# Cross-attention values in three fp32r passes, their operands split on ScalarE and GpSimd

### Which function is being tuned?

```python
def rmsnorm(x, g):
    xf = x.astype(jnp.float32)
    y = xf * lax.rsqrt(jnp.mean(xf * xf, axis=-1, keepdims=True) + EPS)
    return (y * g.astype(jnp.float32)).astype(x.dtype)
...
    h = rmsnorm(x, norm_pre_mix[l])      # x: 1024 tokens x 1024
    z = h @ w_in[l]
...
    mem_n = rmsnorm(mem, mem_norm_g[l])  # mem: 256 tokens x 1024
    xa = cross_attention(h, mem_n, xa_wq[l], xa_wkv[l], xa_wo[l])
...
    k, v = jnp.split(mem_n @ wkv, 2, axis=-1)   # inside cross_attention
```

### What was edited?

The value products become three fp32r passes of 512 columns. ScalarE rounds the gained memory rows (`mem_hi`) and the value weights, GpSimd subtracts (`mem_lo` and the low weights). The split weights lie in the rows of `h_hi` and `h_lo` that later hold the normed x, so the copy of row t into `h_hi` waits for value tile t. ScalarE writes the finished values twice, rounded and in full, and GpSimd subtracts; VectorE no longer does. The squares of x get eight rows instead of two, and one square and one sum go with each key tile. The weights of key tiles 6 and 7 get places of their own, and their loads no longer wait for a slot. The gain of the memory norm is a small input that is loaded first; the large table of parameters is loaded later. Transfers and VectorE's later sums wait on the new counts.

```diff
-        xsq = at("xsq", HT + 14 * ROW, [P, 2, T])
+        xsq = at("xsq", HT + KB * ROW, [P, KB, T])
+        kv_early = at("kv_early", HT + 6 * ROW, [P, 2, KB, P])
...
-        mem_sq = at("mem_sq", ARENA + 14 * ROW, [P, KB, M])
+        mem_sq = at("mem_sq", HT, [P, KB, M])
+        mem_hi = at("mem_hi", ARENA + 14 * ROW, [P, KB, M], F32R)
+        mem_lo = at("mem_lo", ARENA + 8 * ROW, [P, KB, M], F32R)
+        v_t = at("v_t", ARENA + 10 * ROW, [P, MT, D])
...
         def kv_slot(n):
 
+            if n in (6, 7):
+                return kv_early[:, n - 6]
             r = n % KV_RING
             return w_kv[:, KV_SLOT[r]] if r < 4 else w_raw[:, r - 4]
...
-            def values_tile(n):
-                group, pair = (n - KB) // 4, n % 4
-                kv_weights_in(n)
+            def values_tile(i):
+                group, pair = i // 4, i % 4
+                pe.wait_ge(value_split, PIECES + i + 1)
                 for mt in range(MT):
-                    if n in (KB, KB + 4):
+                    rows, out = slice(mt * P, (mt + 1) * P), ps[mt][:, group * HALF:(group + 1) * HALF]
+                    if pair == 0:
                         pe.wait_ge(evac[mt], KB // 2 - 1 + group)
                     for k in range(2):
-                        mm = nc.tensor.matmul(ps[mt][:, group * HALF:(group + 1) * HALF],
-                                              mem_g[:, 2 * pair + k, mt * P:(mt + 1) * P],
-                                              kv_slot(n)[:, 4 * k:4 * k + 4].rearrange("p a n -> p (a n)"),
-                                              start=pair == 0 and k == 0, stop=pair == 3 and k == 1)
+                        b, cols = 2 * pair + k, slice(k * HALF, (k + 1) * HALF)
+                        mm = mm3(out, mem_hi[:, b, rows], mem_lo[:, b, rows], h_hi[:, i, cols], h_lo[:, i, cols], b == 0, b == KB - 1)
                 mm.then_inc(mm_done, 1)
...
-            done(negated(G_MEM))
+            dve.wait_ge(gain_in, 16)
+            done(v.tensor_scalar(der[:, NEG + NEG_GAINS.index(G_MEM)], der[:, MEM_GAIN], -1.0, None, ALU.mult))
...
+            def first_squares():
+
+                dve.wait_ge(mem_sq_done, PIECES + 2)
+                add(x_acc[:], xsq[:, 0], xsq[:, 1]).then_inc(xacc_done, 2)
...
             def square_sums(k):
-                dve.wait_ge(xsq_done, k + 1)
-                if k == 0:
-                    ins = v.tensor_copy(x_acc[:], xsq[:, 0])
-                else:
-                    dve.wait_ge(xacc_done, k)
-                    ins = add(x_acc[:], x_acc[:], xsq[:, k % 2])
-                ins.then_inc(xacc_done, 1)
-
-            keys_scaled(0)
+
+                dve.wait_ge(mem_sq_done, PIECES + k + 1)
+                dve.wait_ge(xacc_done, k)
+                add(x_acc[:], x_acc[:], xsq[:, k]).then_inc(xacc_done, 1)
+
             for n in range(KB):
-                if 1 <= n < 5:
-                    square_sums(2 * n - 2)
-                    square_sums(2 * n - 1)
-                if n + 1 < KB:
-                    keys_scaled(n + 1)
+                keys_scaled(n)
+                if n == 1:
+                    first_squares()
+                elif 1 < n < KB - 1:
+                    square_sums(n)
+                elif n == KB - 1:
+                    token_scales()
                 keys_low(n)
-                if n == 5:
-                    token_scales()
-
-            def values_low(group, mt):
-
-                i = MT * group + mt
-                dve.wait_ge(kv_hi_done, KB + i + 1)
-                cols = slice(group * HALF, (group + 1) * HALF)
-                v.scalar_tensor_tensor(kv_sb[3][:, mt, cols], ps[mt][:, cols], m_rt[:, mt:mt + 1],
-                                       kv_sb[2][:, mt, cols].bitcast(F32), ALU.mult, ALU.subtract).then_inc(evac[mt], 2)
+                if n == KB - 2:
+                    square_sums(KB - 1)
 
...
-                if j == 3:
-                    for mt in range(MT):
-                        values_low(0, mt)
                 for u in range(2):
                     t = 2 * j + u
                     dve.wait_ge(h_hi_done, t + 1)
                     low(h_lo[:, t], x_sb[:, t], h_hi[:, t]).then_inc(h_split, 1)
                 dve.wait_ge(h_split, 2 * j + 2)
-            for mt in range(MT):
-                values_low(1, mt)
-
...
+            dve.wait_ge(value_split, PIECES + VALUES + 4)
             token_sum(2, t_sum[2][:], x_odd[:, :, HALF:], x_even[:, :, HALF:])
             token_sum(3, t4_lo, x_odd[:, :, 0:HALF], t_sum[1][:])
...
+                act.wait_ge(mem_scaled, i + 1)
+                copy(mem_hi[:, 2 * i:2 * i + 2], mem_g[:, 2 * i:2 * i + 2]).then_inc(value_high, 1)
             def square(k):
                 if k % 2 == 0:
                     act.wait_ge(x_piece_in[k // 2], 16)
-                if k >= 2:
-                    act.wait_ge(xacc_done, k - 1)
-                a.activation(xsq[:, k % 2], x_sb[:, k], ACT.Square).then_inc(xsq_done, 1)
-
+                a.activation(xsq[:, k], x_sb[:, k], ACT.Square).then_inc(mem_sq_done, 1)
...
+            def value_weights_high(i):
+
+                n = KB + i
+                r = n % KV_RING
+                act.wait_ge(kv_ring_loaded[r], KV_FIRST[r] + 16 * ((n - 4) // KV_RING + 1 if r > 3 else n // KV_RING))
+                copy(h_hi[:, i], kv_slot(n).rearrange("p k n -> p (k n)")).then_inc(value_high, 1)
+
+            square(0)
+            act.wait_ge(mem_stat, 1)
+            rsqrt(m_r[:], m_acc[:], xa[:, 0:M], 1.0 / D).then_inc(mem_rt, 1)
             for n in range(KB):
-                act.wait_ge(k_scaled, n + 1)
+                act.wait_ge(mem_scaled, PIECES + n + 1)
                 copy(kv_sb[0][:, n], k_t[:, n % 2]).then_inc(kv_hi_done, 1)
-                if 1 <= n < 5:
-                    square(2 * n - 2)
-                    square(2 * n - 1)
-
...
+            def values_out(group):
+
                 act.wait_ge(mem_normed, 1)
+                act.wait_ge(evac[1], KB // 2)
                 act.wait_ge(mm_done, KB + 4 * (group + 1))
                 for mt in range(MT):
                     cols = slice(group * HALF, (group + 1) * HALF)
                     a.activation(kv_sb[2][:, mt, cols], ps[mt][:, cols], ACT.Identity, scale=m_rt[:, mt:mt + 1]).then_inc(kv_hi_done, 1)
-
-            act.wait_ge(x_stat, 1)
+                    a.activation(v_t[:, mt, cols], ps[mt][:, cols], ACT.Identity, scale=m_rt[:, mt:mt + 1]).then_inc(evac[mt], 2)
...
+            act.wait_ge(mem_stat, 2)
             rsqrt(x_r[:], x_acc[:], xb[:], 1.0 / D).then_inc(x_rt, 1)
+            for i in range(2, 6):
+                value_weights_high(i)
             for t in range(KB):
                 act.wait_ge(h_normed, t + 1)
+                act.wait_ge(mm_done, KB + t + 1)
                 copy(h_hi[:, t], x_sb[:, t]).then_inc(h_hi_done, 1)
-                if t == 5:
-                    values_high(0)
-            values_high(1)
+                if t == 1:
+                    for i in range(6, VALUES):
+                        value_weights_high(i)
+                if t == 3:
+                    values_out(0)
+            values_out(1)
+            for mt in range(MT):
+                act.wait_ge(evac[mt], KB)
...
+            def mem_low(i):
+
+                pool.wait_ge(value_high, i + 1)
+                rows = slice(2 * i, 2 * i + 2)
+                nc.gpsimd.tensor_tensor(mem_lo[:, rows], mem_g[:, rows], mem_hi[:, rows].bitcast(F32), ALU.subtract).then_inc(value_split, 1)
+
+            def value_weights_low(i):
+
+                pool.wait_ge(value_high, PIECES + i + 1)
+                pool.wait_ge(xacc_done, max(2, i + 1))
+                nc.gpsimd.tensor_tensor(h_lo[:, i], kv_slot(KB + i).rearrange("p k n -> p (k n)"), h_hi[:, i].bitcast(F32),
+                                        ALU.subtract).then_inc(value_split, 1)
+
+            def values_low(group, mt):
+
+                pool.wait_ge(evac[mt], KB // 2 + 2 * (group + 1))
+                cols = slice(group * HALF, (group + 1) * HALF)
+                nc.gpsimd.tensor_tensor(kv_sb[3][:, mt, cols], v_t[:, mt, cols], kv_sb[2][:, mt, cols].bitcast(F32),
+                                        ALU.subtract).then_inc(value_split, 1)
...
             wo = (N_WO - N_CONF) // 2 - SEVENS
+            for i in range(PIECES):
+                mem_low(i)
+            for i in range(VALUES):
+                value_weights_low(i)
             for u in range(2):
-                split(0, u, 2 * M0 + 2 * u - 2)
+                split(0, u, PIECES + VALUES, value_split)
+            for group in range(2):
+                for mt in range(MT):
+                    values_low(group, mt)
...
             def kv_weights(n):
 
-                if n >= KV_RING:
+                if n >= KB + KV_RING:
+                    sp.wait_ge(value_split, PIECES + n + 1 - KB - KV_RING)
+                elif n >= KB:
                     sp.wait_ge(mm_done, n + 1 - KV_RING)
```

(81 more changed lines are left out.)

### What did one profiled run look like?

How to read it: one execution, slowest core, us unless ns; L and a number is a source line. 1 busy time by engine, 2 the same in 40 slices (tenths; PEclk the granted TensorE clock), 3 DMA queues, 4 the chain that set the end, 5 groups by cost and what they waited for, 6 DMA issues and landing times.

```text
span 2409.9 us, 31480 instructions
## 1 busy us (share of the span) xinstructions
PE 2389.6 (99%) x11815; PEld 1966.9 (82%) x11815; DVE 1684.2 (70%) x1834; ACT 807.6 (34%) x1183; POOL 1268.4 (53%) x948
## 2 busy tenths in 40 slices
PE   9999999999999999999999999999999999999998
PEld 6788888888788888888878888888887888888887
DVE  6889889888988888879765537652896444444464
ACT  4443342455122222221122214253444434342422
POOL 0677773343322223223767766745767666656564
PEclk9999999999999999999999999999999999999999
DMA  7322323111211111124864445522542212131253
GB/s 283 124 95 96 131 113 124 61 61 61 78 44 44 44 44 44 44 89 142 267 214 141 150 140 160 180 97 70 169 137 74 93 62 96 57 101 56 84 176 123
DMA packets 93049, 263.28 MB, mean 109 GB/s; under 512 B 8592, under 2 KB 13968, under 8 KB 91920
## 3 DMA queue, kind: packets, MB, share of 16 engines
q1 hardware_dynamic: 77392, 227.26, 27.2%
q10 hardware_dynamic: 15552, 34.61, 4.1%
HBM read 214.64 MB, written 47.19 MB: 109 GB/s over the span
## 4 chain that ended last, share of the span: by engine, by line
PE 91%; DVE 5%; issue 2%; ACT 1%; DMA 0%; POOL 0%; ACTq 0%; DVEq 0%; SPq 0%
PE ps L532 24%; PE ps L534 24%; PE ps L533 24%; PE xb L534 2%; PE xb L532 2%; PE xb L533 2%; PE xa L532 2%; PE xa L534 2%; PE xa L533 2%; PE ps L625 1%; PE xb L766 1%; DVE hg_qp L1148 1%; PE xb L795 1%; DVE hg_f L1148 1%; PE xb L798 1%
## 5 line engine op out<-in xcount | busy, mean ns | idle before, releaser
L2791 POOL TENSOR_TENSOR small<-small 128x1 f32<-128x1 f32 x176 | 52.9, 301 | 784.8 <-PE ps L534 610.2
L2794 POOL TENSOR_TENSOR w_lo<-w_raw,w_hi 128x1024 fp32r<-128x1024 f32 x176 | 456.5, 2594 | 14.7
L532 PE MATMUL ps<-h_hi,w_hi 128*128 128x512 f32 x928 | 368.1, 397 | 0.2 <-DVE hg_zc L1577 0.2
L534 PE MATMUL ps<-h_hi,w_lo 128*128 128x512 f32 x928 | 362.0, 390 | 0.0
L533 PE MATMUL ps<-h_lo,w_hi 128*128 128x512 f32 x928 | 361.7, 390 | 0.0
L2876 POOL TENSOR_TENSOR m_lo<-m_raw,m_hi 128x512 fp32r<-128x512 f32 x144 | 199.8, 1403 | 146.4 <-ACT m_hi L2184 143.0
L532 PE MATMUL ps<-yb_hi,w_hi 128*128 128x512 f32 x608 | 238.7, 393 | 0.0
L534 PE MATMUL ps<-yb_hi,w_lo 128*128 128x512 f32 x608 | 236.6, 389 | 0.0
L533 PE MATMUL ps<-yb_lo,w_hi 128*128 128x512 f32 x608 | 236.6, 389 | 0.0
L532 PEld LDWEIGHTS ps<-h_hi,w_hi 128*128 128x128 f32 x928 | 174.2, 188 | 37.3 <-issue 0.8
L534 PEld LDWEIGHTS ps<-h_hi,w_lo 128*128 128x128 f32 x928 | 174.2, 188 | 36.9
(11 more groups left out here) (428 smaller groups left out, 5591.2 us busy)
## 6 DMA issues: line engine op xcount, KB each, us to landing
w_raw<-wall SPq DMA_DIRECT2D x230, 512.0 KB, 3.4
m_raw<-wall SPq DMA_DIRECT2D x96, 256.0 KB, 2.7
gst<-gate_d SPq DMA_DIRECT2D x24, 512.0 KB, 4.9
x_d<-xx ACTq DMA_DIRECT2D x16, 512.0 KB, 3.6
raw_odd<-wall SPq DMA_DIRECT2D x14, 512.0 KB, 4.1
x_sb<-xT SPq DMA_DIRECT2D x4, 1024.0 KB, 12.5
w_kv<-wall SPq DMA_DIRECT2D x8, 512.0 KB, 9.3
kv_d<-kv SPq DMA_DIRECT2D x4, 1024.0 KB, 6.6
```

The source lines that it names most:

```text
L532: nc.tensor.matmul(out, wh, xh, start=start, stop=False, skip_group_check=onto)
L534: return nc.tensor.matmul(out, wl, xh, start=False, stop=stop, skip_group_check=onto)
L2791: nc.gpsimd.tensor_tensor(small[:, 13:14], small[:, 12:13], small[:, 12:13], ALU.add)
L2794: nc.gpsimd.tensor_tensor(w_lo[:, u], w_raw[:, u], w_hi[:, u].bitcast(F32), ALU.subtract).then_inc(w_split, 1)
```

### How fast was the old version?

| | |
|---|---|
| median of 3 runs | 2411.95 us (2411.81 to 2411.98) |
| profiled execution | 2411.73 us, span 2409.9 us |
| granted TensorE clock, mean | 0.998 |
| busy: PE / weight load | 2389.6 / 1966.9 us (99% / 82%) |
| busy: DVE / ACT / POOL | 1684.2 / 807.6 / 1268.4 us |
| busy in the first 130 us: PE / DVE / ACT / POOL | 125.15 / 98.03 / 55.70 / 45.62 us |
| chain that ended last, by engine | PE 91%, DVE 5%, issue 2%, ACT 1% |

### What was predicted before the run?

TensorE was taken to bound the kernel; 5.4 us from the values and 3 us from waits made 8.4 us at most, less 2 to 3 us for GpSimd's new work, some 6 us earlier: likeliest 2406 us, range 2403.5 to 2410.5.

### What happened to the run time?

The kernel now needs 0.71% more time.

The changed kernel takes 2429.74 us (median of six runs, 2428.22 to 2430.21), against 2411.97 us for the kernel before on the same chips: 1.0071 times as long, 95% interval 1.0061 to 1.0080. It is 17.8 us slower. The profiled execution took 2428.22 us, its span is 2426.4 us, 16.5 us more than before.

What follows compares the result with a forecast made beforehand.

Steps and rivals of the forecast that it cites:

- Three passes save 5.4 us of TensorE time: Value products on TensorE: 64 records in 27.47 us become 96 passes of 0.23 us, 22 us, so 5.4 us less.
- Two waits before the values go, 3 us: TensorE before the values: waits of 1.33 us for key weights and 1.48 us before the x sum vanish, counted 3 us.
- GpSimd keeps pace with the value tiles: Value-weight split: a GpSimd subtraction takes 2.35 us, about a TensorE tile's 2.75; two of eight ready before the x sum.
- a gain of 6 us: M0's first half on TensorE was to end some 6 us earlier, after the deduction for GpSimd's new work.
- VectorE's low parts stretch, 2 to 3 us off: Normed x for M0: six GpSimd subtractions stretch VectorE's low-part pairs, 4.31 instead of 2.42 us; 2 to 3 us deducted.
- A little for the stores of the values, which wait for four more subtractions: Behind M0's first half: value stores gate ScalarE's next write; slack looked like a few us, a little allowed.
- The strongest way to the other side, about 2430 us, by GpSimd at 6.7 us per subtraction: Six value-weight subtractions from 40 us end at 80, M0 starts near 85 instead of 67 us; chance of slower 0.06.

### Why was the prediction wrong?

**The main cause.** The change kept GpSimd busy for 34.9 us just while VectorE made the normed x, and beside GpSimd's subtractions VectorE's operations take about two to three times as long: a pair of scalings 6.64 instead of 2.48 us, a pair of low parts 6.68 instead of 2.42. VectorE lost 20.3 us there, against 1.7 us in the kernel before; its last row of x was done at 87.7 instead of 67.5 us, and M0 waited. (In the kernel before, M0 began at 66.8 us, took some 0.7 us per row and came to the last row at 72.0 us: some 4.5 us of slack.) With those subtractions cut to 8 columns and every wait left in place, the kernel took 2411.21 us, 18.5 us less than the changed kernel's 2429.74. With six such subtractions added to the kernel before, for nobody, it took 2424.26 us, 12.3 us more.

**How the engines meet.** In the changed kernel one GpSimd subtraction and one VectorE operation pass per 3.34 us, in turn; alone they take about 2.35 and 1.21 us. That looks like one waiting for the other and not like both at reduced speed. The Trainium skill says so in "SBUF — State Buffer", sections "Who interferes with whom" and "Summary: rules for kernel authors": a VectorE instruction with two inputs in SBUF contends with a GpSimd instruction that reads SBUF, and the second to issue blocks until the first is done. This case's traces agree nearly: a turn took 3.34 us, and both operations alone add up to 3.56; the blocking itself is no record in them. VectorE's evacuation of values, with one operand in PSUM, took 1.41 us a pair beside a GpSimd subtraction in the kernel before, and 1.40 us with GpSimd idle in the kernel with six subtractions added, which fits that rule too.

**Step by step.**
- *Three passes save 5.4 us of TensorE time.* Right in itself: passes step by 0.23 us at the full clock. With the subtractions cut to 8 columns, the values ran from 36.8 to 58.9 us, 22 us, as forecast.
- *Two waits before the values go, 3 us.* Right for the rest of the change: with the values put back to plain fp32 and all else kept, the kernel took 2408.02 us, 4.0 us less than before, and the x sum began at 34.74 instead of 37.97 us. In the changed kernel the gain was lost at once. Two subtractions of value weights ran from 33.27 to 38.11 us beside the last sum of squares, which took 3.35 instead of 1.21 us, and the x sum began at 39.33 us.
- *GpSimd keeps pace with the value tiles.* Right for the tiles themselves: TensorE waited 1.3 us in all for the low value weights. But a subtraction took 3.34 us in turn with VectorE, not 2.35, so the split of M0's first weights behind them ended at 71.9 us, while a gain of 6 us needed M0 to start near 61 us.
- *VectorE's low parts stretch, 2 to 3 us off.* This is the step that failed. I saw the pair that took 4.31 instead of 2.42 us, and named the collision. But that pair had met GpSimd for part of its length only, and I charged a small sum instead of one GpSimd operation for every VectorE operation in the stretch. I also left the scalings out, which read two tiles in SBUF as well and stretched as much. The term measured 18.6 us, VectorE's loss of 20.3 less the 1.7 of the kernel before: M0 came to its last row of x at 88.0 instead of 72.0 us, 16 us later and not 6 us earlier.
- *A little for the stores of the values, which wait for four more subtractions.* No loss shows there: from the last row of x to the end the changed kernel took 2338.7 us, and the kernel with six subtractions added, whose stores wait as before, 2341.5.
- *The strongest way to the other side, about 2430 us, by GpSimd at 6.7 us per subtraction.* The time is nearly the measured one, by luck, for the mechanism is another: GpSimd slowed by some 1.4 times, VectorE by up to 2.7 times, M0 started at 71.95 us and not near 85, and M0 stood for VectorE's rows (6.7 us of waits after it had begun) more than for its weights (3.4 us).

**What it brought besides.** TensorE's granted clock fell to 0.50 (1.2 GHz) after it had stood still, for the x sum (3.77 instead of 1.95 us) and M0's first passes (0.43 instead of 0.23 us a step). That is a part of the loss, some 3 us by these rows, and a consequence of the waits.

**Where a gain would have to come from.** Moved to VectorE the eight subtractions cost less than on GpSimd (2417.85 us), but still made the kernel slower than before. Even with them cut to 8 columns the kernel only came level with the one before (2411.21 us), as GpSimd's split of M0's weights and of the finished values then met the middle rows of x and TensorE waited 4.6 us. In every variant tried that saved time on the value products, VectorE's rows of x came too late for M0. The rest of the change without the three passes is a small gain (2408.02 us). Whether another place for GpSimd's work would let the saving of the passes through was not tried.

### What carries over to other kernels?

Work given to GpSimd is not free for VectorE: count how many VectorE operations with two tiles in SBUF will run beside it on the critical path, and add a little less than one GpSimd operation to each, as long as GpSimd's work lasts (here 2.1 us per operation, beside subtractions of 2.35 us). Read the price from a stretch in which both engines run without pause; a pair that overlaps only partly shows too little. Shortening TensorE's part helps only as far as the next engine's chain has slack: here that was some 4.5 us.

### What did the runs show of the hardware that was not expected?

- Two engines in turn so exactly: in the changed kernel four GpSimd subtractions took 13.38 us and two VectorE operations 6.68 us, both 3.34 us apiece.
- The turn follows GpSimd's operation: the six added subtractions, on other tiles, took 16.06 us, 2.7 us each, and VectorE's pairs beside them 5.63 and 5.74 us, 2.8 to 2.9 us an operation.
- Tiny operations suffer too: GpSimd's add of one column, 0.20 us in the kernel before, took 0.99 and 1.17 us in the changed one beside VectorE.
- The loss is not of one size: over the stretch in which x is scaled and split, VectorE lost 0.36 us per us of GpSimd's busy time with the subtractions cut to 8 columns and 0.58 us in the changed kernel.
